# Stick-breaking attention: scores by stacked rounded halves, formed a second time in the bank of the sums

**Profiler page.** One profiled execution on the slowest core, in us unless ns is written; L12 is line 12 of the kernel. 1 busy time (PEld: TensorE's weight loads), 2 busy tenths in 40 slices (PEclk: granted clock), 3 DMA queues, 4 the chain that ended last, 5 costly groups with the idle time before them and its releaser, 6 DMA issues. The chain is left out here.

```text
span 3150.0 us, 48082 instructions
## 1 busy us (share of the span) xinstructions
PE 3061.4 (97%) x19172; PEld 2605.8 (83%) x19172; DVE 1808.8 (57%) x3220; ACT 1292.5 (41%) x2673; POOL 402.1 (13%) x398
## 2 busy tenths in 40 slices
PE   8999999999999999999999999999999999999997
PEld 6878888887878888888888888888888878888886
DVE  4885533435965434357566467474576665574655
ACT  4445432434355423244373343232643743332325
POOL 1031000001031000002113302010003034010010
PEclk9999999999999999999999999999999999999999
DMA  4111232222201222322100122223232000222221
GB/s 177 57 54 41 82 105 94 94 88 85 84 1 68 96 105 94 114 87 90 66 1 2 44 87 97 96 92 110 80 102 81 1 2 29 87 97 97 93 95 61
DMA packets 37292, 239.36 MB, mean 76 GB/s; under 512 B 4432, under 2 KB 5200, under 8 KB 15056
## 3 DMA queue, kind: packets, MB, share of 16 engines
q1 hardware_dynamic: 36080, 233.58, 21.7%
q10 hardware_dynamic: 992, 2.73, 0.3%
HBM read 234.19 MB, written 2.10 MB: 75 GB/s over the span
## 5 line engine op out<-in xcount | busy, mean ns | idle before, releaser
L278 PE MATMUL ps<-b_hl,bff_whl 128*128 128x512 f32 (+1 forms) x840 | 313.6, 373 | 0.0
L279 PE MATMUL ps<-b_hl,bff_whl 128*128 128x512 f32 (+1 forms) x840 | 313.2, 373 | 0.0
L280 PE MATMUL ps<-b_hl,bff_whl 128*128 128x512 f32 (+1 forms) x840 | 313.2, 373 | 0.0
L261 DVE SCALAR_TENSOR_TENSOR bff_whl<-ring,b_cols,bff_whl 128x512 fp32r<-128x512 f32 (+3 forms) x288 | 194.7, 737 | 186.3 <-ACT bff_whl L248 186.1
L248 ACT ACTIVATE bff_whl<-ring,b_cols 128x512 fp32r<-128x512 f32 (+3 forms) x288 | 173.4, 674 | 168.7 <-PE ps L280 168.7
L278 PE MATMUL ps<-a_hl,aff_whl 128*128 128x512 f32 (+1 forms) x648 | 238.9, 369 | 0.0
L279 PE MATMUL ps<-a_hl,aff_whl 128*128 128x512 f32 (+1 forms) x648 | 238.5, 368 | 0.0
L280 PE MATMUL ps<-a_hl,aff_whl 128*128 128x512 f32 (+1 forms) x648 | 238.5, 368 | 0.0
L258 DVE TENSOR_TENSOR aff_whl<-ring,aff_whl 128x512 fp32r<-128x512 f32 x160 | 99.8, 686 | 216.5 <-ACT aff_whl L246 216.4
L278 PE MATMUL ps<-aff_whl,a_hl 128*128 128x512 f32 (+5 forms) x544 | 204.9, 377 | 4.5 <-DVE a_hl L689 2.2
L279 PE MATMUL ps<-aff_whl,a_hl 128*128 128x512 f32 (+5 forms) x544 | 202.3, 372 | 0.0
(11 more groups left out here) (508 smaller groups left out, 7231.9 us busy)
## 6 DMA issues: line engine op xcount, KB each, us to landing
ring<-in_a_w_ff SPq DMA_DIRECT2D x64, 1024.0 KB, 4.7
ring<-in_b_w_up SPq DMA_DIRECT2D x32, 1024.0 KB, 4.8
ring<-in_a_w_in SPq DMA_DIRECT2D x16, 1024.0 KB, 4.7
ring<-in_b_w_down SPq DMA_DIRECT2D x16, 1024.0 KB, 4.8
ring<-in_b_w_in_att SPq DMA_DIRECT2D x12, 1024.0 KB, 4.7
ring<-in_b_w_up SPq DMA_DIRECT2D x16, 768.0 KB, 4.1
ring<-in_b_w_in_conv SPq DMA_DIRECT2D x12, 768.0 KB, 4.2
ring<-in_a_w_out SPq DMA_DIRECT2D x8, 1024.0 KB, 4.9
```

Source lines behind the costliest of these rows:

```text
L261: self.c.nc.vector.scalar_tensor_tensor(out=self.part(j, 1, k), in0=src[:, k, :], scalar=g[:, row + k:row + k + 1], in1=self.part(j, 0, k) ...
L278: nc.tensor.matmul(bank, sh, mh, start=start, stop=False)
L279: nc.tensor.matmul(bank, sh, ml, start=False, stop=False)
L280: return nc.tensor.matmul(bank, sl, mh, start=False, stop=stop)
```

**Timings so far.**

| | us |
|---|---|
| time, median of 3 runs | 3152.51 (3150.51 to 3156.5) |
| span of the profiled execution | 3150.0 |
| TensorE busy (matmul) | 3061.4, 97% |
| VectorE busy | 1808.8, 57% |
| ScalarE busy | 1292.5, 41% |
| GpSimd busy | 402.1, 13% |
| mean granted clock of TensorE | 0.996 |

**Reference program.**

```python
        strict = key_pos[None, :] < tq[:, None]
        z = jnp.einsum('bqhd,bkhd->bhqk', qb, k).astype(jnp.float32) * scale
        log_1m = jnp.where(strict, jax.nn.log_sigmoid(-z), 0.0)
        log_stick = lax.cumsum(log_1m, axis=3, reverse=True) - log_1m
        a = jnp.where(strict, jnp.exp(jax.nn.log_sigmoid(z) + log_stick), 0.0)
        return jnp.einsum('bhqk,bkhd->bqhd', a.astype(v.dtype), v)
```

**Modification.**

- For heads 1 to 3, queries and keys are split once into a rounded part and a rest. The query's two parts are stacked in the 128 rows of `qs`; `khi` holds the key's rounded part in both halves, `klo` its rest in one half and zeros in the other. ScalarE makes the rounded parts, VectorE the rests, GpSimd the zeros.
- The scores of a unit are formed with the mask as a further product: for heads 1 to 3 from `khi` and `klo`, for head 0 unsplit as before. They are formed twice, in one of three banks for the softplus, and one unit later in one of three other banks, in which the sums are then accumulated on top of them.
- The softplus is max(z, ln(1 + exp(min(z, 16)))): VectorE caps, ScalarE makes two passes, VectorE takes the maximum. The pass Abs, the masked scores in SBUF and VectorE's addition of z to the sums are gone.
- A is stored in 5 tiles of 128 columns instead of 8.

```diff
+            def masked_dots(bank, h, j, alone):
+                q, k = slice(j * P, SEQ), slice(j * P, (j + 1) * P)
+                if h == 0:
+                    nc.tensor.matmul(bank, kT[own(h), h // 2, k], qT[own(h), h // 2, q], start=True, stop=False)
+                    return nc.tensor.matmul(bank[:, 0:P], c.ident, c.cst("strictT"), start=False, stop=alone)
+                nc.tensor.matmul(bank, khi[:, h - 1, k], qs[:, h - 1, q], start=True, stop=False)
+                nc.tensor.matmul(bank, klo[:, h - 1, k], qs[:, h - 1, q], start=False, stop=False)
+                return nc.tensor.matmul(bank[:, 0:P], eye[:], hide[:], start=False, stop=alone)
 ...
-                        if i >= 4:
-                            pe.wait_ge(masked, i - 3)
-                        nc.tensor.matmul(c.ps[:, i % 4, 0:SEQ - j * P], kT[b:b + HD, pair, j * P:(j + 1) * P],
-                                         qT[b:b + HD, pair, j * P:], start=True, stop=True).then_inc(dots, 1)
+                        if j == TT - 1 and h >= 1:
+                            pe.wait_ge(lows, 2 * h)
+                            pe.wait_ge(cleared, 1)
+                        if i >= 3:
+                            pe.wait_ge(softs, i - 2)
+                        bank = c.ps[:, i % 3, 0:SEQ - j * P]
+                        masked_dots(bank, h, j, True).then_inc(dots, 1)
                     if i == 1:
                         c.stay_busy(pe, 6, 8)
+                    u = i - 1
+                    if 0 <= u < U:
+                        h, j = units[u]
+                        if u >= 3:
+                            pe.wait_ge(weights, u - 2)
+                        masked_dots(c.ps[:, 3 + u % 3, 0:SEQ - j * P], h, j, False)
                     u = i - 2
 ...
-                        bank = c.ps[:, 4 + u % 2, 0:SEQ - j * P]
-                        if u >= 2:
-                            pe.wait_ge(weights, u - 1)
+                        bank = c.ps[:, 3 + u % 3, 0:SEQ - j * P]
                         pe.wait_ge(softs, u + 1)
                         ins = nc.tensor.matmul(bank, c.cst("minus_from"), sp_[:, h % 2, j, 0:SEQ - j * P],
-                                               start=True, stop=(j == TT - 1))
+                                               start=False, stop=(j == TT - 1))
 ...
+                nc.scalar.copy(eye[:], c.ident)
+                nc.scalar.copy(hide[:], c.cst("strictT"))
+                def split_high(h):
+                    n, pair = h - 1, h // 2
+                    nc.scalar.copy(qs[own(h), n, :], qT[own(h), pair, :]).then_inc(highs, 1)
+                    nc.scalar.copy(khi[own(h), n, :], kT[own(h), pair, :]).then_inc(highs, 1)
+                    nc.scalar.copy(khi[other_half(h), n, :], kT[own(h), pair, :]).then_inc(highs, 1)
+                split_high(1)
                 nc.scalar.preload_act_table_set("natural_log_exp_and_others")
 ...
-                        nc.scalar.activation(ei, z[:, i % 3, 0:w], ACT.Abs).then_inc(act_step, 1)
-                        nc.scalar.activation(ei, ei, ACT.Exp, scale=-1.0).then_inc(act_step, 1)
+                        nc.scalar.activation(ei, ei, ACT.Exp).then_inc(act_step, 1)
                         nc.scalar.activation(ei, ei, ACT.Ln, bias=1.0).then_inc(logs, 1)
+                    if i in (2, 6):
+                        split_high(2 + i // 6)
 ...
-                        act.wait_ge(joined, u + 1)
+                        act.wait_ge(sums, u + 1)
 ...
+                def split_low(h):
+                    n, pair = h - 1, h // 2
+                    dve.wait_ge(highs, 3 * n + 1)
+                    nc.vector.tensor_tensor(qs[other_half(h), n, :], qT[own(h), pair, :],
+                                            qs[own(h), n, :].bitcast(F32), ALU.subtract).then_inc(lows, 1)
+                    dve.wait_ge(highs, 3 * n + 3)
+                    dve.wait_ge(cleared, 1)
+                    nc.vector.tensor_tensor(klo[own(h), n, :], kT[own(h), pair, :],
+                                            khi[own(h), n, :].bitcast(F32), ALU.subtract).then_inc(lows, 1)
 ...
-                        nc.vector.tensor_tensor(z[:, i % 3, 0:w], c.ps[:, i % 4, 0:w], hide[:, 0:w],
-                                                ALU.add).then_inc(masked, 1)
+                        nc.vector.tensor_scalar(e[:, i % 3, 0:w], c.ps[:, i % 3, 0:w], SP_TOP, None, ALU.min
+                                                ).then_inc(capped, 1)
+                    if i in (1, 4, 8):
+                        split_low(1 + i // 4)
 ...
-                        nc.vector.scalar_tensor_tensor(out=sp_[:, h % 2, j, 0:w], in0=z[:, u % 3, 0:w],
-                                                       scalar=0.0, in1=e[:, u % 2, 0:w], op0=ALU.max,
-                                                       op1=ALU.add).then_inc(softs, 1)
-                        total = c.ps[:, 4 + u % 2, 0:w]
-                        dve.wait_ge(sums, u + 1)
-                        nc.vector.tensor_tensor(total, total, z[:, u % 3, 0:w], ALU.add).then_inc(joined, 1)
+                        nc.vector.tensor_tensor(sp_[:, h % 2, j, 0:w], c.ps[:, u % 3, 0:w], e[:, u % 3, 0:w], ALU.max
+                                                ).then_inc(softs, 1)
 ...
+                nc.gpsimd.memset(klo[:].bitcast(F32), 0.0).then_inc(cleared, 1)
```

More of the change, by code:

```diff
@@ L56 @@
 CMP_LEN, CMP_STRIDE, CMP_HIDDEN = 32, 16, 128
+SP_TOP = 16.0
 N_CMP = (SEQ - CMP_LEN) // CMP_STRIDE + 1
@@ L3844, in stick_breaking @@
         sb = lambda n, s: ctx.enter_context(c.tile(name + n, s, F32))
-        e = sb("e", [P, 2, SEQ])
-        sp_, A = sb("sp", [P, 2, TT, SEQ]), sb("A", [P, 2, 2, SEQ])
+        sbr = lambda n, s: ctx.enter_context(c.tile(name + n, s, F32R))
+        e = sb("e", [P, 3, SEQ])
+        sp_, A_ = sb("sp", [P, 2, TT, SEQ]), sb("A", [P, 2, 5 * P])
+        A = lambda h, j, a, b: A_[:, h % 2, (2 * P if j == 0 else 0) + a:(2 * P if j == 0 else 0) + b]
         aT = sb("aT", [P, 2, TT, SEQ])
-        z, hide = sb("z", [P, 3, SEQ]), sb("hide", [P, SEQ])
+        qs, khi, klo = (sbr(n, [P, SB_H - 1, SEQ]) for n in ("qs", "khi", "klo"))
+        eye, hide = sbr("eye", [P, P]), sbr("hide", [P, P])
         xo, gain, half = other
@@ L3852, in stick_breaking @@
         sq, ssq = sb("sq", shape), sb("ssq", [P, TT, heads])
-        with c.stage(name, "squared", "summed", "powered", "hidden", "dots", "masked", "act_step", "logs", "softs", "suffix", "sums", "joined", "weights",
-                     "outs", "kept") as (block, squared, summed, powered, hidden, dots, masked, act_step, logs, softs, suffix, sums, joined,
-                                         weights, outs, kept):
+        with c.stage(name, "squared", "summed", "powered", "cleared", "highs", "lows", "dots",
+                     "capped", "act_step", "logs", "softs", "suffix", "sums", "weights", "outs", "kept") as (
+                block, squared, summed, powered, cleared, highs, lows, dots,
+                capped, act_step, logs, softs, suffix, sums, weights, outs, kept):
+            own = lambda h: slice(HD * (h % 2), HD * (h % 2 + 1))
+            other_half = lambda h: own(h + 1)
+            def masked_dots(bank, h, j, alone):
[6 more added lines that the diff above has]
+                return nc.tensor.matmul(bank[:, 0:P], eye[:], hide[:], start=False, stop=alone)
             @block.tensor
@@ L3860, in _ @@
                         h, j = units[i]
-                        b, pair = HD * (h % 2), h // 2
-                        if i >= 4:
-                            pe.wait_ge(masked, i - 3)
-                        nc.tensor.matmul(c.ps[:, i % 4, 0:SEQ - j * P], kT[b:b + HD, pair, j * P:(j + 1) * P],
-                                         qT[b:b + HD, pair, j * P:], start=True, stop=True).then_inc(dots, 1)
+                        if j == TT - 1 and h >= 1:
[5 more added lines that the diff above has]
+                        masked_dots(bank, h, j, True).then_inc(dots, 1)
                     if i == 1:
                         c.stay_busy(pe, 6, 8)
+                    u = i - 1
[4 more added lines that the diff above has]
+                        masked_dots(c.ps[:, 3 + u % 3, 0:SEQ - j * P], h, j, False)
                     u = i - 2
@@ L3881, in _ @@
                                 pe.wait_ge(suffix, 2 * h + (TT - 2 - j))
-                                later = A[:, h % 2, j, 0:SEQ - (j + 1) * P]
+                                later = A(h, j, 0, SEQ - (j + 1) * P)
                             ins = nc.tensor.matmul(bank[:, P:], c.cst("minus_ones"), later, start=False, stop=True)
@@ L3911, in _ @@
                         w = SEQ - j * P
[L3912 to L3915, removed]
-                        nc.scalar.activation(ei, z[:, i % 3, 0:w], ACT.Abs).then_inc(act_step, 1)
-                        act.wait_ge(act_step, 2 * i + 1)
-                        nc.scalar.activation(ei, ei, ACT.Exp, scale=-1.0).then_inc(act_step, 1)
```

(45 more changed lines are left out.)

**After the run.** The edit hardly moved the run time (+0.23%).

The changed kernel took 3161.64 us, the median of 13 runs (3158.19 to 3163.6), beside 3154.44 us of the kernel before in 13 runs (3150.0 to 3156.5). The ratio is 1.0023, with a 95% interval of 1.0016 to 1.003: slower by about 7.2 us.

What follows compares the result with a forecast made beforehand. TensorE was taken to set the stick-breaking stage's pace once earlier heads' outputs are interleaved. Terms 4 + 1.3 - 1.5, given as about 3.5 us a layer, 7 in both, led to 3159 us, from 3151 to 3166.

Steps and rivals of the forecast that it cites:

- the first head's term: Start of the stick-breaking stage: doubled unsplit products and ScalarE's casts before its table load make the first head 4 us later.
- the doubled scores' term: TensorE in the three later heads: scores formed twice cost about 0.4 us more a head, 1.3 us a layer.
- Waits removed: Later heads and end of the stage: shorter ScalarE and VectorE work removes about 1.5 us of waits.
- The strongest way to the other side: Later heads: scores drain less, every remaining wait goes, 1.5 us gained each, about 3146 us; faster by over 0.2% had 0.13.

**Why the prediction was right: the sum held, not all of its terms.**

The forecast was 3159 us, from 3151 to 3166, as 7 us on the 3152.51 us known then (which would be 3159.5); measured were 3161.64 us, 7.2 us slower than the 3154.44 us of 13 runs (ratio 1.0023, interval 1.0016 to 1.003). The sum was misadded: 4 + 1.3 - 1.5 us a layer are 3.8, not 3.5. Measured were 3.59: 4.28 us in the first head, and 0.69 us given back behind it. That the sum came so close is partly luck, for the first head's term came out partly for another reason than the one given, and the doubled scores' term measured nothing.

**The main cause** is work that the change puts on TensorE in the first head: head 0's unsplit scores are formed a second time, and both formings get an unsplit mask product. Put alone into the kernel before, these products lengthened the stage from 43.08 to 47.61 us, by 4.53 us, 4.45 of them within the first head. The rest of the change gives back 0.94 us of that, for the changed stage takes 46.67 us. Two stages make 7.2 us.

**First head, forecast 4 us later: right in size, partly wrong in reason.** It lost 4.28 us. The work itself was put at some 5 us; from start to start it is 5.90 us, 4.32 in the second formings and 1.58 in the masks of the first, and 1.38 of that stands behind the next head's first scores. The forecast added a later start of ScalarE, behind 2.5 us of casts (2.30 measured), to the doubled products. With the casts moved behind the table load and the first two units, ScalarE's first exponent started 2.34 us earlier, and the next head's first scores still 9.29 us after the stage's start, to the hundredth. TensorE has no wait in these 9.29 us, so nothing that ScalarE does late can show there. Delays on the other engines show once TensorE has less to do: with head 0's second forming left out, 4.32 us of its work, the stage gained only 1.78 us, and 2.02 us of waits for VectorE and ScalarE appeared that were not there. Of these, 0.55 us follow from the late start and the rest from later casts and rests; no run takes out both the second forming and the casts, so that division is read from one trace alone.

**Later heads, forecast 0.4 us more each for doubled scores, 1.3 us a layer (three times 0.4 are 1.2): the score products were priced rightly, the head was not.** In the fourth head the eight score groups take 3.57 us from start to start, where four unsplit products took 3.08: 0.49 more. But from the fourth head's first scores to the sums of its second key tile (1651.45 to 1659.96 before, 1655.29 to 1663.80 changed) both kernels take 8.51 us. The other products of the head fell by the same 0.49 us: the eight products with v in front of a 512-wide score take 0.81 us instead of 0.93, though nothing in them changed. The step that failed is the forecast's 1.3 us a layer: in the fourth head it is nothing. The price of a changed product was read from its own step, and its neighbours' steps moved with it. This is read from the timelines; no run doubles the scores of the later heads alone.

**Waits removed, forecast 1.5 us: 1.28 net.** TensorE's six waits inside the stage before, 2.42 us by its rows, are gone. The forecast saw them at the start and the end of the stage; 1.61 us stood between the second head's first scores and the fourth's. One wait is new, 1.14 us in the third head, for weights that stand behind three casts on ScalarE, and this the forecast didn't see. Behind the first head the stage gained only 0.69 us (0.56 in the second head and 0.72 at the end, less 0.59 in the third), for TensorE's own steps grew by the other 0.59 us there, the last second forming of head 0 among them.

**Where the expected gain went.** The change drops a pass of ScalarE and an addition of VectorE from every unit. Leaving that pass out of the kernel before, with nothing put in its place, shortened the stage by 1.07 us, from 43.08 to 42.01, though about 7.5 us of ScalarE's work were gone. A shorter chain on ScalarE can only take away TensorE's waits for it, 2.42 us a stage, and it took 1.06 of them. The change pays for a gain of about one us a stage with four us on the engine that had none to spare.

The strongest way to the other side, later heads 1.5 us faster each, couldn't come: that is 4.5 us a stage, and all waits together were 2.42.

**What to carry to other kernels.**

Where one engine sets the pace, as TensorE does here, work that is moved to it costs nearly its full time and brings back only the waits that it removes; leave the removed work out of the old kernel first, to see what that wait is worth. When two delays run side by side, price each by taking it out of the changed kernel and by putting it alone into the old one, for they don't add. And read the cost of a new product from the time of the whole head, not only from its own step.

**What the runs showed of the hardware that was not expected.**

**The step of a 128-row product is longer in front of a 64-row one.** The same unsplit mask product of 128 columns (head 0's, left in four-byte form) takes 0.42 us from start to start in front of a score product of 64 rows (1632.17 to 1632.59) and 0.33 us in front of a sum of 128 rows (1633.21 to 1633.54). The rounded mask, put in its place, shows the same gap, 0.26 and 0.17 us. This fits the fourth head, where 128-row scores shortened their neighbours. The products behind differ in operands too, and no run isolates the rows.

**The unsplit form costs 0.16 us more for 128 columns** (0.42 against 0.26, 0.33 against 0.17). The Trainium skill, page "FP8 and Floating Point Precision", section "TensorE Precision Notes", says that a true four-byte product takes four passes through the array. By that, three more passes of 128 columns at 2.4 GHz are an estimated 0.16 us, and the trace agrees with this difference; the passes themselves it doesn't show, for it has two records for each unsplit product.

**The granted clock can fall where TensorE hardly rests.** With head 0's masks taken from the rounded identity, the clock fell to 0.50 of full speed, 1.2 GHz, within 3 us of the stage's start, and stayed there some 16 us, in which TensorE was busy throughout: in both layers of one trace, with 1.30 us of idle time ahead of the stage, and in one layer of two of another, with 0.78 us, under the same instructions. A stage with such a fall took 55.75 us where the one without took 46.26. The changed kernel has the same 0.78 us with unsplit masks, its mean clock was 0.995 or 0.996 in all 13 runs, and the profile shows 1.00 in its first head. So a fall doesn't need the longer wait, and the rounded masks don't always bring one; what decides stays open, and the longer wait with unsplit masks was not run. The Trainium skill, page "TensorE: Matmul & The Clock Gate", section "What's actually happening", says that the hardware judges TensorE's activity at times that don't start with the program. That would fit one layer falling and the other not, but no run here shows it.
